# A transformer step in which layer 2's eight prompt-row attention rounds become one batch, and two row sums move from GpSimd to VectorE

## The edit

In layer 2 the eight rounds of the prompt tile are taken out of the loop. Their scores are made together, behind the last turned key, into four PSUM banks; VectorE takes maxima of all heads in one instruction for each map and subtracts them, ScalarE takes two exponentials of 1,024 columns, VectorE sums and normalises. Their transposes and value products come in two jobs (grouped-query, then differential) around the first rounds of the loop, which now has 32 rounds, two of them started among the projection's units. Layer 1 keeps its 40 rounds. In both layers the sums f_1 and f_2 and their low parts are made by VectorE, each in two halves of 640 columns, one at the end of a round (rounds 3 to 12 for the sums; 11, 12, 15 and 16 for the low parts). GpSimd keeps the later sum f_3. The gate products start at round 18 in layer 2. The diff, cut:

```diff
+        own = [at(f"prompt_prob{m}", [P, QH // 2 + DH, P], off) for m, off in enumerate((R + 15 * K, Z + 48 * K))]
+        own_max, own_sum, own_inv, own_mix = (at(f"prompt_{x}", [P, 2, QH // 2 + DH], R + 19 * K + 64 * i)
+                                              for i, x in enumerate(("max", "sum", "inverse", "mix")))
         od = at("od", [P, TT, DH, P], R + 15 * K)
...
-        att = [("g", hp, t) for hp in range(QH // 2) for t in range(TT)]
-        att += [("d", h, t) for h in range(DH) for t in range(TT)]
+        heads = [("g", hp) for hp in range(QH // 2)] + [("d", h) for h in range(DH)]
+
+        def rounds_from(t0):
+
+            return [(kind, h, t) for kind, h in heads for t in range(t0, TT)]
+
+        own_heads = [(kind, h, 0) for kind, h in heads]
+        N_OWN, OWN_STEPS, OWN_SCALED, OWN_FREE = len(own_heads), 12, 9, 4
+        att = rounds_from(0)
         NA = len(att)
...
+        OWN_AT, OWN_EXP_AT = ("x", CH_KD + 1, TT - 1), ("z", CH_VD, 4)
         AHEAD = {("z", CH_VD, 3): 0, ("z", CH_VD + 1, 0): 1, ("z", CH_VD + 1, 2): 2}
+        AHEAD_OF_OWN = {("z", CH_VD + 1, 0): 0, ("z", CH_VD + 1, 2): 1}
         late = units_of().index(("z", CH_VD, 3))
...
+        def own_scores(m):
+
+            return flat(m).rearrange("p (h k) -> p h k", k=P)
...
+        def steps_of(rounds):
+
+            start = rounds.index(("d", 0, 2)) if OWN_JOBS == 0 else NA // 2 + 2
+            to = list(itertools.accumulate(0 if i < start else 1 if i < NA and rounds[i][2] == 0 else 2 for i in range(NA + OWN_JOBS)))
+            to = [min(n, 2 * N_KEPT * KD) for n in to]
+            assert to[-1] == 2 * N_KEPT * KD
+            return to, [n - m for n, m in zip(to, [0] + to)]
...
-        SUM_STEPS = 8
+        SUM_1, SUM_2 = 6, 10
+        OWN_SUMS = SUM_2
+        SUM_STEPS = OWN_SUMS + 3
+        SUM_FROM, SUM_HIGH_AT, SUM_LOW_AT = 3, (9, 13), ((11, 12), (15, 16))
...
+            OWN_JOBS = 0 if first else 2
+            if not first:
+                att = rounds_from(1)
+                NA = len(att)
+                AHEAD = AHEAD_OF_OWN
+                late = units_of().index(("z", CH_VD, 2))
+            N_JOBS = OWN_JOBS + NA
+            steps_to, gate_steps = steps_of(att)
...
-                    if first:
-                        pool.wait_ge(n_lo, KD)
-                    else:
-                        pool.wait_ge(n_lo, 2 * KD)
-                    pool.wait_ge(x_moved, 16)
                     f32 = lambda x: x.bitcast(F32)
-                    add_up(f_1[1], f32(h_21[0]), f32(h_22[0]), ALU.add)
-                    add_up(f_1[0], f32(h_21[1]), f32(h_22[1]), ALU.add)
-                    summed(2)
-                    add_up(f_1[1], f_1[1], f_1[0], ALU.add)
-                    summed(3)
-                    add_up(f_2[1], f_1[1], f32(h_11[0]), ALU.subtract)
-                    summed(4)
-                    add_up(f_2[1], f_2[1], f32(h_11[1]), ALU.subtract)
-                    for n, s in enumerate((s_1, s_2)):
-                        pool.wait_ge(a_hi, n + 1)
-                        pool.tensor_tensor(s[1], (f_1, f_2)[n][1], f32(s[0]), ALU.subtract).then_inc(a_lo, 1)
-                    pool.wait_ge(t_o, NA)
+                    pool.wait_ge(t_o, N_JOBS)
                     add_up(f_3[1], f32(h_11[0]), f32(h_21[0]), ALU.subtract)
                     add_up(f_3[0], f32(h_11[1]), f32(h_21[1]), ALU.subtract)
-                    summed(7)
+                    summed(OWN_SUMS + 2)
                     add_up(f_3[1], f_3[1], f_3[0], ALU.add)
                     assert n_step[0] == SUM_STEPS
                     pool.wait_ge(a_hi, 3)
...
+                    def own_exps():
+                        for m in range(2):
+                            act.wait_ge(b_step, B_STEP0 + 2 * m + 2)
+                            act.activation(own[m][:, :, :], own[m][:, :, :], ACT.Exp).then_inc(b_exp, 1)
...
+                        if OWN_JOBS and u == OWN_EXP_AT:
+                            own_exps()
...
+                    def keep_own_T(j):
+
+                        act.wait_ge(t_tr, j + 1)
+                        if j == 0:
+                            low_ready(act, N_WIN)
+                        w = (2 if j == 0 else 1) * (N_OWN // 2) * P
+                        act.activation(prob_T_of(j, first).rearrange("p m t q -> p (m t q)")[:, 0:w], turned_flat[:, 0:w], ACT.Copy).then_inc(t_pt, 1)
...
+                    if OWN_JOBS:
+                        keep_own_T(0)
                     for i in range(NA + 2):
                         if len(AHEAD) <= i < NA:
                             exps(i)
+                        if i == 2 and OWN_JOBS:
+                            keep_own_T(1)
                         if i == 4 and not first:
                             hi(N_WIN + 1)
                         if i >= 2:
                             keep_T(i - 2)
-                        if i in (12, 13):
-                            sum_high(i - 12)
-                        for u in halves_done(i) if i < NA and not first else ():
+                        if i in SUM_HIGH_AT:
+                            sum_high(SUM_HIGH_AT.index(i))
...
+                    def own_step(ins):
+
+                        n_own[0] += 1
+                        ins.then_inc(b_step, 1)
+                        dve.wait_ge(b_step, B_STEP0 + n_own[0])
...
+                    def by_head(x, m, h0, h1):
+                        return x[:, m, h0:h1].unsqueeze(2).to_broadcast([P, h1 - h0, P])
+
+                    def own_maxima():
+                        dve.wait_ge(b_s, 1)
+                        for m in range(2):
+                            own_step(dve.tensor_reduce(own_max[:, m, :], own_scores(m), AX.X, ALU.max))
+                            own_step(dve.tensor_tensor(own[m][:, :, :], own_scores(m), by_head(own_max, m, 0, N_OWN), ALU.subtract))
+
+                    def own_sums():
+                        for m in range(2):
+                            dve.wait_ge(b_exp, m + 1)
+                            own_step(dve.tensor_reduce(own_sum[:, m, :], own[m][:, :, :], AX.X, ALU.add))
+
+                    def own_normalise():
+                        hg = N_OWN // 2
+                        own_step(dve.reciprocal(own_inv[:, :, :], own_sum[:, :, :]))
+                        for m in range(2):
+                            own_step(dve.tensor_tensor(own[m][:, 0:hg, :], own[m][:, 0:hg, :], by_head(own_inv, m, 0, hg), ALU.mult))
+                        own_step(dve.scalar_tensor_tensor(out=own_mix[:, 0, hg:N_OWN], in0=own_sum[:, 0, hg:N_OWN], scalar=neg_lam[:, 0:1],
+                                                          in1=own_inv[:, 1, hg:N_OWN], op0=ALU.mult, op1=ALU.mult))
+                        own_step(dve.tensor_tensor(own[1][:, hg:N_OWN, :], own[1][:, hg:N_OWN, :], by_head(own_mix, 0, hg, N_OWN), ALU.mult))
+                        own_step(dve.tensor_tensor(own[0][:, hg:N_OWN, :], own[0][:, hg:N_OWN, :], own[1][:, hg:N_OWN, :], ALU.add))
+                        assert n_own[0] == OWN_STEPS
+
+                    def keep_own_o(j):
+
+                        dve.wait_ge(t_pv, j + 1)
+                        out = psum[:, 7, :].rearrange("p (h q) -> p h q", q=P)
+                        if j == 0:
+                            dve.tensor_copy(q_T[:, QG:QG + QH // 2, 0:P], out).then_inc(t_o, 1)
+                        else:
+                            dve.wait_ge(s_store, 16 * 4)
+                            dve.tensor_tensor(od[:, 0, :, :], out, by_head(own_inv, 0, N_OWN // 2, N_OWN), ALU.mult).then_inc(t_o, 1)
+
...
+                    sum_parts = [(f_1[1], f32(h_21[0]), f32(h_22[0]), ALU.add), (f_1[0], f32(h_21[1]), f32(h_22[1]), ALU.add),
+                                 (f_1[1], f_1[1], f_1[0], ALU.add),
+                                 (f_2[1], f_1[1], f32(h_11[0]), ALU.subtract), (f_2[1], f_2[1], f32(h_11[1]), ALU.subtract)]
+
+                    def add_part(n):
+
+                        k, half = divmod(n, 2)
+                        ks = slice(half * KH // 2, (half + 1) * KH // 2)
+                        dst, x, y, op = sum_parts[k]
+                        if n == 0:
+                            dve.wait_ge(n_lo, KD if first else 2 * KD)
+                            dve.wait_ge(x_moved, 16)
+                        if k >= 2:
+                            dve.wait_ge(a_step, n - 1)
+                        dve.tensor_tensor(dst[:, ks, :], x[:, ks, :], y[:, ks, :], op).then_inc(a_step, 1)
+
+                    def low_part(n, half):
+
+                        s, f = ((s_1, f_1), (s_2, f_2))[n]
+                        ks = slice(half * KH // 2, (half + 1) * KH // 2)
+                        dve.wait_ge(a_hi, n + 1)
+                        ins = dve.tensor_tensor(s[1][:, ks, :], f[1][:, ks, :], f32(s[0])[:, ks, :], ALU.subtract)
+                        if half == 1:
+                            ins.then_inc(a_lo, 1)
+
+                    if OWN_JOBS:
+                        own_maxima()
```

(139 more changed lines are left out.)

7 lines of the change are left out of this document (4 added, 3 removed).

## What the kernel has to compute

```python
def gqa_attention(q, k, v):
    ...
    s = jnp.einsum('bqhgd,bkhd->bhgqk', qi, k, preferred_element_type=F32) * scale
    p = jax.nn.softmax(s, axis=-1)
    return jnp.einsum('bhgqk,bkhd->bqhgd', p.astype(v.dtype), v)

def diff_attention(q, k, v, lam_params, lambda_init, subln_g):
    ...
    s = jnp.einsum('bqhmd,bkhmd->bhmqk', qi, k, preferred_element_type=F32) * scale
    p = jax.nn.softmax(s, axis=-1)
    a = p[:, :, 0] - lam * p[:, :, 1]
    return jnp.einsum('bhqk,bkhe->bqhe', a.astype(v.dtype), v)

def merge_branches(u_f, o_g, o_d, gates, w_f, w_go, w_do, w_out):
    g_f, g_g, g_d = jnp.split(jax.nn.sigmoid(gates), N_BRANCHES, axis=-1)
    merged = (g_f * (fourier_mix(u_f) @ w_f)
              + g_g * (o_g @ w_go)
              + g_d * (o_d @ w_do))
    return merged @ w_out
```

## Where the time went without the edit

| | before |
|---|---|
| median of 3 runs | 1900.53 us (1897.12 to 1905.34) |
| the profiled execution's own time | 1900.18 us |
| span of its trace | 1898.1 us |
| TensorE (PE) busy | 1712.7 us (90%) |
| VectorE (DVE) busy | 958.4 us (50%) |
| ScalarE (ACT) busy | 720.6 us (38%) |
| GpSimd (POOL) busy | 500.0 us (26%) |

### One profiled run, no edit

How to read it: one execution, slowest core, us unless ns; L and a number is a source line. 1 busy time by engine, 2 the same in 40 slices (tenths; PEclk the granted TensorE clock), 3 DMA queues, 4 the chain that set the end, 5 groups by cost and what they waited for, 6 DMA issues and landing times. The chain is left out here.

```text
span 1898.1 us, 34721 instructions
## 1 busy us (share of the span) xinstructions
PE 1712.7 (90%) x13363; PEld 1348.4 (71%) x13363; DVE 958.4 (50%) x1861; ACT 720.6 (38%) x1394; POOL 500.0 (26%) x268
## 2 busy tenths in 40 slices
PE   5999999989999996899689999788899999778994
PEld 4799966669999984233288998567899998622332
DVE  4275477776666526111283753766757662611114
ACT  4343355553334422111254434655543333211113
POOL 1302411036455512000101033300655563100004
PEclk8999999999999998999889999999999999898996
DMA  7422177852533408899442221000323222688955
GB/s 281 159 86 68 59 252 243 268 170 84 184 125 98 149 20 342 297 364 370 161 155 103 68 68 37 1 1 1 112 67 94 74 98 105 255 303 340 394 193 199
DMA packets 170647, 305.97 MB, mean 161 GB/s; under 512 B 12530, under 2 KB 123250, under 8 KB 169716
## 3 DMA queue, kind: packets, MB, share of 16 engines
q1 hardware_dynamic: 146352, 227.10, 34.5%
q10 hardware_dynamic: 18372, 55.69, 8.0%
q0 software_dynamic: 5760, 20.97, 2.9%
HBM read 517.89 MB, written 41.68 MB: 295 GB/s over the span
## 5 line engine op out<-in xcount | busy, mean ns | idle before, releaser
L2482 PE MATMUL psum<-xw,h_T 128*32 128x512 f32 x1792 | 205.3, 607 | 17.4 <-DMA xw<-w_expert 15.1
L821 POOL TENSOR_TENSOR wlo<-raw,whi 128x2048 fp32r<-128x2048 f32 x25 | 115.3, 4610 | 367.4 <-ACT whi L901 367.4
L184 PE MATMUL psum<-whi,h_hi 128*128 128x256 f32 x720 | 210.0, 292 | 0.5 <-ACT v_tok L1015 0.5
L184 PE MATMUL psum<-whi,h_lo 128*128 128x256 f32 x720 | 203.5, 283 | 0.0
L184 PE MATMUL psum<-wlo,h_hi 128*128 128x256 f32 x720 | 203.5, 283 | 0.0
L981 ACT ACTIVATE prob<-psum,small_stats 128x640 f32<-128x640 f32 (+1 forms) x160 | 112.0, 705 | 134.7 <-DVE small_stats L1384 134.5
L2482 PEld LDWEIGHTS psum<-xw,h_T 128*32 128x32 f32 x1792 | 55.2, 111 | 145.9 <-issue 119.3
L1384 DVE TENSOR_REDUCE small_stats<-psum 128x1 f32<-128x640 f32 (+1 forms) x160 | 107.2, 711 | 97.0 <-PE psum L1688 72.5
L2378 DVE TENSOR_TENSOR gated_x<-psum,sig_x 128x256 f32<-128x256 f32 x28 | 11.9, 425 | 254.2 <-ACT sig_x L2076 254.2
L184 PEld LDWEIGHTS psum<-whi,h_hi 128*128 128x128 f32 x720 | 137.5, 191 | 3.0 <-issue 1.8
L184 PEld LDWEIGHTS psum<-wlo,h_hi 128*128 128x128 f32 x720 | 137.9, 192 | 0.0
(11 more groups left out here) (381 smaller groups left out, 4041.8 us busy)
## 6 DMA issues: line engine op xcount, KB each, us to landing
xw<-w_expert SPq DMA_DIRECT2D x376, 512.0 KB
xw<-w_expert ACTq DMA_DIRECT2D x296, 512.0 KB
raw<-w_in SPq DMA_DIRECT2D x46, 1024.0 KB, 5.3
wm_rest<-w_mod SPq DMA_DIRECT2D x40, 1024.0 KB, 5.2
y_rows<-y_sel SPq DMA_DIRECT2D x100, 128.0 KB, 5.9
h_sel<-h_rows ACTq DMA_DIRECT2D x22, 512.0 KB, 7.0
wm<-w_mod SPq DMA_DIRECT2D x4, 2048.0 KB, 17.5
raw<-w_out SPq DMA_DIRECT2D x8, 1024.0 KB, 5.0
```

The lines of the kernel that those rows point to most:

```text
L184: mm = pe.matmul(dst, st, mv[q], start=start and n == 0, stop=stop and n == 2)
L821: pool.tensor_tensor(wlo[i % 2][:, :, :], raw[i % 2][:, :, :], whi[i % 2][:, :, :].bitcast(F32), ALU.subtract).then_inc(w_lo, 1)
L2482: mm = pe.matmul(psum[list_rows(q), i % 2, :], hT[i % 2][:, kc, q, :], xw[q][c][:, k * 512:(k + 1) * 512], start=(kc == 0), stop=(kc == KD ...
```

## Measured

New time over old: 0.9891, so faster.

| | before | after |
|---|---|---|
| median | 1900.24 us (1897.12 to 1905.34, 4 runs) | 1879.49 us (1877.08 to 1881.06, 4 runs) |
| ratio | | 0.9891, 95% interval 0.987 to 0.9911 |
| the profiled execution's own time | 1900.18 us | 1881.06 us |

What follows compares the result with a forecast made beforehand. Layer 2's attention was taken as bounded by a loop through TensorE, VectorE and ScalarE. Savings of 20.6 + 7 less 8, 1 and 1, about 17 us, should carry to the end: 1884 us, range 1874 to 1894.

Steps and rivals of the forecast that it cites:

- seven prompt rounds out of the loop: Layer 2's attention: seven of eight prompt rounds stand behind the projection and leave the path, 7 x 2.95 = 20.6 us saved.
- batch's products in the projection: Layer 2's projection: 1 us lost to queueing there.
- two of VectorE's half passes in one round: Layer 2's rounds: two passes falling in one round exceed VectorE's 1.15 us idle time, 1 us lost.
- VectorE's half passes: Fourteen passes of 640 elements, each under 0.9 us, should fit VectorE's 1.15 us of idle time per layer 2 round.
- A prompt round costs 2.95 us: Layer 2's loop: 19.05 us between prompt rounds, less four 640-key rounds of 16.1 us, leaves about 2.95 us.
- GpSimd's delay of 7 us: Layer 2's rounds beside GpSimd's sums: stretched VectorE multiplications cost an estimated 7 us, which should go with GpSimd idle.
- The batch's start, 8 us: Behind layer 2's projection: VectorE keeps batch outputs before its next two maxima, costing an estimated 5 and 3 us.
- Layer 1 unchanged: Layer 1's rounds: VectorE idles only 0.78 us; the sums' cost was set equal to the contention removed.
- The slow case, 1912 us: Passes lengthen rounds by a microsecond in both layers, batch wholly on the path (about 20 us more); slower: chance 0.04.

## Review

### Why the prediction was right, and which of its terms were off

**The main cause.** The prediction said that layer 2's attention gets about 17 us shorter, because seven prompt rounds leave a loop that VectorE, ScalarE and TensorE run through in turn, and that nothing behind it takes the time back. Layer 2's attention, measured from GpSimd's last weight pass ahead of it to the sum that follows it, fell from 190.87 to 173.14 us, and the kernel from 1900.24 to 1879.49 us. With the batch alone, and GpSimd keeping its sums, the stage took 182.69 us; with the sums alone on VectorE, 186.71. So the batch alone gives 8.2 us of the 17.7, the sums alone 4.2, and in these traces 5.3 come only with both; the whole times, 11.8 and 7.0 us shorter with one part alone and 18.5 to 20.8 with both, do not show the last. Nothing behind the stage took the gain back: up to GpSimd's first weight pass behind layer 2's merge it is 17.5 us, and 17.1 in a second pair of traces.

**The ledger.** VectorE's timeline of the kernel before, where the maxima of each round start (L1384; 128x128 is a prompt round):

```profile
1163.63 1.55 DVE L1384 TENSOR_REDUCE small_stats<-psum 128x1 f32<-128x640 f32 x2 [4.26 <-PE psum L1688]
...
1170.86 1.56 DVE L1384 TENSOR_REDUCE small_stats<-psum 128x1 f32<-128x640 f32 x2 [4.55 <-PE psum L1688]
...
1174.89 1.55 DVE L1384 TENSOR_REDUCE small_stats<-psum 128x1 f32<-128x640 f32 x2 [1.15 <-PE psum L1688]
...
1178.06 0.49 DVE L1384 TENSOR_REDUCE small_stats<-psum 128x1 f32<-128x128 f32 x2 [0.30 <-PE psum L1684]
...
1184.39 1.56 DVE L1384 TENSOR_REDUCE small_stats<-psum 128x1 f32<-128x640 f32 x2 [0.98 <-PE psum L1688]
...
1189.97 1.54 DVE L1384 TENSOR_REDUCE small_stats<-psum 128x1 f32<-128x640 f32 x2
...
1196.31 1.54 DVE L1384 TENSOR_REDUCE small_stats<-psum 128x1 f32<-128x640 f32 x2
...
1200.81 1.56 DVE L1384 TENSOR_REDUCE small_stats<-psum 128x1 f32<-128x640 f32 x2 [0.87 <-PE psum L1688]
```

```profile
1244.40 0.49 DVE L1384 TENSOR_REDUCE small_stats<-psum 128x1 f32<-128x128 f32 x2 [0.29 <-PE psum L1684]
...
1248.93 1.56 DVE L1384 TENSOR_REDUCE small_stats<-psum 128x1 f32<-128x640 f32 x2 [0.99 <-PE psum L1688]
...
1267.96 1.55 DVE L1384 TENSOR_REDUCE small_stats<-psum 128x1 f32<-128x640 f32 x2 [1.38 <-PE psum L1688]
...
1273.53 1.56 DVE L1384 TENSOR_REDUCE small_stats<-psum 128x1 f32<-128x640 f32 x2 [3.05 <-PE psum L1688]
...
1303.78 0.49 DVE L1384 TENSOR_REDUCE small_stats<-psum 128x1 f32<-128x128 f32 x2
...
1307.54 1.56 DVE L1384 TENSOR_REDUCE small_stats<-psum 128x1 f32<-128x640 f32 x2 [1.37 <-PE psum L1688]
```

| term of layer 2's attention | predicted us | measured us |
|---|---|---|
| seven prompt rounds out of the loop | -20.6 | -23.4 |
| VectorE's multiplications stretched by GpSimd's sums, gone | -7 | -5.2 |
| VectorE's multiplications stretched by GpSimd's weight pass, new | 0 | +2.6 |
| a weight rounding of ScalarE, now hidden | 0 | -1.8 |
| the first gate products, now mostly hidden | 0 | -1.3 |
| batch's outputs ahead of two maxima | +8 | +8.5 |
| batch's products in the projection | +1 | +1.7 |
| two of VectorE's half passes in one round | +1 | +0.5 |
| the end of the stage, behind the last maxima | 0 | +0.8 |
| sum | -17.6 | -17.6 |

- **A prompt round costs 2.95 us: under-sized.** It was read from five rounds of 19.05 us in which the next round caught up a delay: from the prompt round's maxima to the next it was 3.81 us there (1225.35 to 1229.16). In a quiet stretch the way into a prompt round is 3.17 us and the way out 4.53 (1244.40 to 1248.93) for the four that follow grouped-query rounds, and 3.76 (1303.78 to 1307.54) for the three that follow differential rounds. Less the 4.03 us of one normal step these are 3.67 and 2.9 us: 4 x 3.67 + 3 x 2.9 = 23.4. With all 40 rounds kept and only the sums moved, a prompt round again added 3.67 us.
- **GpSimd's delay of 7 us: the step that failed.** Against 4.03 us the gaps 5.58 (1184.39 to 1189.97), 6.34 and 4.50 us, and one longer and one shorter gap around GpSimd's low parts, make 5.2 us. The prediction also held that with GpSimd idle the delay would go. GpSimd was not idle: its pass over the next gate weights fell beside two multiplications (4.10 us) and made that round 6.62 us, 2.6 us too long. Before, the same pass had met an idle VectorE. Net 2.6 us were gained, not 7. With only the sums moved, the pass stretched a pair of multiplications too, to 5.29 us. In the kernel with that pass moved among the differential heads the long multiplications were short again (1.02 us), but a one-column multiplication beside the moved pass took 3.33 us, to the end of the pass, and the stage stayed at 173.87 us. The pass and VectorE's idle time in the kernel before, as GpSimd's and VectorE's timelines have them:

```profile
1179.34 4.71 POOL L821 TENSOR_TENSOR wlo<-raw,whi 128x2048 fp32r<-128x2048 f32 x1 [20.25 <-ACT whi L901]
```

```profile
1178.65 1.02 DVE L1396 TENSOR_SCALAR prob<-prob,small_stats 128x640 f32<-128x640 f32 x2
1183.11 0.29 DVE L1423 COPY q_T<-psum 128x128 f32<-128x128 f32 x1 [3.44 <-PE psum L1777]
```

- **What stretches, and what does not.** Multiplications within SBUF stretch beside a GpSimd pass, and maxima that read PSUM do not (before, those at 1189.97 us took 1.54 us beside GpSimd's pass of 1189.85 us, as long as any other). The Trainium skill, "Advanced Engine Details and Errata", Mode Summary, says that VectorE's second SBUF port is shared with GpSimd, so that GpSimd and VectorE instructions in a two-port mode block each other; "GPSIMD Engine Reference", Specifications, adds those with two SBUF inputs. The traces agree with that.
- **What was hidden better was not foreseen.** Before, ScalarE's 1.9 us rounding of weights (from 1177.36 us) stood in front of a prompt round's exponentials, and 1178.06 to 1184.39 is 6.33 us, 1.8 above the quiet 4.53. The first gate products stretched a step to 5.57 us (1267.96 to 1273.53). After, the rounding falls into the round that the multiplications stretch anyway, and the first gate products cost 0.26 us (1246.46 to 1250.75 is 4.29). That gives 3.1 us.
- **That the sum came out was luck.** The 3.1 us and the 2.8 us of the prompt rounds, neither foreseen, made up for the 4.4 us that the failed step lost and the 1.5 us by which the other terms were off. Forecast and ledger both end at 17.6 us, though the terms do not agree.
- **The batch's start, 8 us: right in cause and size.** The forecast was that VectorE, keeping the batch's two outputs ahead of its next two maxima, makes these wait for the batch's products. From the second to the third and from the third to the fourth maxima of 640 keys it is 11.64 and 8.15 us (1163.25, 1174.89, 1183.04), before 7.23 and 4.03. With the two outputs kept behind the maxima the stage fell by a further 5.0 us, so the order carries 5.0 of the 8.5 us and 3.5 stay; the median, 1875.64 us, is lower too, but not by more than the runs scatter.
- **VectorE's half passes: right.** They were forecast to fit into its idle time, and take 0.82 us each; rounds with one pass stay at 4.03 us.
- **Layer 1 unchanged: right** within what can be told. The forecast set the cost of the half passes there equal to the contention that goes. Its attention and merge took 413.28 and 413.32 us before, 412.73 and 412.94 after, between the same GpSimd passes.
- **The slow case, 1912 us: its sum does not follow.** A microsecond for each of the twelve rounds with half passes in both layers and 20 us for the batch would put 44 us on the 1884, 1928 us. This case did not come about.

The forecast time, 1884 us, was 4.5 us above the measured one. The medians differ by 20.8 us and the stage by 17.7; a second trace of the kernel before started 4.4 us earlier than the first with nothing changed, which is more than what is left. In the second pair of traces the spans differ by 17.8 us and the stages by 17.6. With the interval of the ratio (17 to 25 us) nothing outside the stage is shown to be real.

### What to carry to other kernels

Price a short round in a pipelined loop by its way in and its way out in a quiet stretch, less one normal step, not by a period that holds a delayed neighbour. When work leaves an engine whose passes slow another, follow what else that engine does: a pass that fell on idle time may land beside the hot instructions once the order shifts. A batch in front of a loop should hand its results over behind the loop's first critical instruction, not ahead of it; here that order was worth 5.0 us of the stage in one trace.

### What the hardware showed that was not expected

A VectorE instruction on one column can last as long as the rest of a GpSimd pass: 3.33 us instead of 0.22, to within 0.02 us of the pass's end. GpSimd itself was not slowed in that overlap (4.55 us, and 4.6 us for a pass ahead of the rounds). Where VectorE began first, GpSimd was the one that lost: at the end of the changed kernel's stage a VectorE pass over 2,560 columns began at 1311.59 us and took 3.32, and GpSimd's sum begun at 1312.18 took 5.57 us, where the one ahead of it took 2.97. After a wait of 3.22 us TensorE's next scores took 2.50 us instead of 1.35; its granted clock was a mean of 0.52 of 2.4 GHz from 1177 to 1180 us, near the 1.2 GHz level.
